# Samples' attention in the tail's first round, and the prompt's cache stores in the prompt's attention

## What was changed

`sa` enters in round 0 on GpSimd, ScalarE, TensorE and VectorE too; on SyncE three of its idle rounds go. The stores of `cmp_p`, `sel_p` and `win_p` leave `nsa_sp` and are issued in `at_sp`, ahead of the fourth tile's heads; the barrier behind `at` waits for them, where the tail's end did.

```diff
--- before.py
+++ after.py
@@ -1915,7 +1915,7 @@
                                  allow_slow_non_contiguous=True).then_inc(ml_zo_out, 16)
 
         def tail_end_sp(sp):
-            sp.wait_ge(outputs_stored, sp.due(outputs_stored, 16 * (12 + 27 + 3)))
+            sp.wait_ge(outputs_stored, sp.due(outputs_stored, 16 * (12 + 27)))
 
 
         def ml_begin_gp(gp, p):
@@ -2510,8 +2510,7 @@
             for g in range(2):
                 sp.eng.dma_start(swc[64 * g:64 * g + 64, :, 64 * g:64 * g + 64], I["nsa_wc"][0, :, g].rearrange("c d e -> d c e"),
                                  allow_slow_non_contiguous=True).then_inc(pool_weights_in, 16)
-            for _ in range(4):
-                yield
+            yield
             sp.wait_ge(vector_for_sync, sp.due(vector_for_sync))
             rows = lambda o: o.rearrange("t c g d -> t (c g d)")
             for name, c in (("cmp", 0), ("sel", 256)):
@@ -3097,9 +3096,6 @@
                                  allow_slow_non_contiguous=True).then_inc(pool_weights_in, 16)
             for i in range(2):
                 load_queries(sp, NQb[:, i], i * P, P, nq_in[i])
-            rows = lambda o: o.rearrange("t c g d -> t (c g d)")
-            sp.eng.dma_start(rows(O["cmp_p"][0, 0]), pR[0:TP, 256:512],
-                             allow_slow_non_contiguous=True).then_inc(outputs_stored, 16)
             for _ in range(NSA_LOADS + 4):
                 yield
             sp.wait_ge(vector_for_sync, sp.due(vector_for_sync))
@@ -3111,10 +3107,6 @@
                                      allow_slow_non_contiguous=True).then_inc(pooled_moved, 16)
             yield
             sp.wait_ge(vector_for_sync, sp.due(vector_for_sync))
-            sp.eng.dma_start(rows(O["sel_p"][0, 0]).rearrange("(i p) c -> p i c", p=P), NR[:, :, 0:256],
-                             allow_slow_non_contiguous=True).then_inc(outputs_stored, 16)
-            sp.eng.dma_start(rows(O["win_p"][0, 0]).rearrange("(i p) c -> p i c", p=P), NR[:, 4:8, 256:512],
-                             allow_slow_non_contiguous=True).then_inc(outputs_stored, 16)
             for _ in range(3):
                 yield
             for i in range(2, 8):
@@ -3438,6 +3430,13 @@
                     sp.wait_ge(heads_stored[0], 64)
                     sp.wait_ge(heads_stored[1], 32)
                     rows_of(sp, 0)
+                    rows = lambda o: o.rearrange("t c g d -> t (c g d)")
+                    sp.eng.dma_start(rows(O["cmp_p"][0, 0]), pR[0:TP, 256:512],
+                                     allow_slow_non_contiguous=True).then_inc(outputs_stored, 16)
+                    sp.eng.dma_start(rows(O["sel_p"][0, 0]).rearrange("(i p) c -> p i c", p=P), NR[:, :, 0:256],
+                                     allow_slow_non_contiguous=True).then_inc(outputs_stored, 16)
+                    sp.eng.dma_start(rows(O["win_p"][0, 0]).rearrange("(i p) c -> p i c", p=P), NR[:, 4:8, 256:512],
+                                     allow_slow_non_contiguous=True).then_inc(outputs_stored, 16)
                 sp.wait_ge(heads_out, sp.due(heads_out))
                 for g in range(2):
                     sp.eng.dma_start(mixT[512 + 256 * g:768 + 256 * g, i * P:(i + 1) * P].rearrange("(r d) c -> d r c", d=DH),
@@ -3445,6 +3444,7 @@
                                      allow_slow_non_contiguous=True).then_inc(heads_stored[i % 2], 16)
             sp.wait_ge(heads_stored[0], sp.due(heads_stored[0], 128))
             sp.wait_ge(heads_stored[1], sp.due(heads_stored[1], 128))
+            sp.wait_ge(outputs_stored, sp.due(outputs_stored, 16 * 3))
 
         def at_gp(gp):
             g_ = gp.eng
@@ -4243,7 +4243,7 @@
             for p in range(2):
                 for _ in alternate(3, lane(gp, p, rw_begin_gp, rw_make_gp, rw_chain_gp), lane(gp, p, ml_begin_gp, ml_make_gp, ml_chain_gp)):
                     pass
-            for _ in weave(lane(gp, 2, rw_begin_gp, rw_make_gp, rw_chain_gp), lane(gp, 2, ml_begin_gp, ml_make_gp, ml_chain_gp), chain(idle(3), sa_gp(gp)), chain(idle(NSA_FIRST), nsa_gp(gp))):
+            for _ in weave(lane(gp, 2, rw_begin_gp, rw_make_gp, rw_chain_gp), lane(gp, 2, ml_begin_gp, ml_make_gp, ml_chain_gp), sa_gp(gp), chain(idle(NSA_FIRST), nsa_gp(gp))):
                 pass
             eng.sem_inc(stage_ends, 1)
             eng.wait_ge(stage_ends, gp.met())
@@ -4262,7 +4262,7 @@
             for p in range(2):
                 for _ in weave(dense_act(act, 0, p + 1), alternate(3, lane(act, p, rw_begin, rw_make_act, rw_chain_act), lane(act, p, ml_begin_act, ml_make_act, ml_chain_act))):
                     pass
-            for _ in weave(lane(act, 2, rw_begin, rw_make_act, rw_chain_act), lane(act, 2, ml_begin_act, ml_make_act, ml_chain_act), chain(idle(3), sa_act(act)), chain(idle(NSA_FIRST + NSA_LOADS), nsa_act(act))):
+            for _ in weave(lane(act, 2, rw_begin, rw_make_act, rw_chain_act), lane(act, 2, ml_begin_act, ml_make_act, ml_chain_act), sa_act(act), chain(idle(NSA_FIRST + NSA_LOADS), nsa_act(act))):
                 pass
             stage_banks(act)
             eng.sem_inc(stage_ends, 1)
@@ -4294,7 +4294,7 @@
             for p in range(2):
                 for _ in weave(alternate(3, lane(pe, p, rw_begin_pe, rw_make_pe, rw_chain_pe), lane(pe, p, ml_begin_pe, ml_make_pe, ml_chain_pe)), dense_pe(pe, 0, p + 1)):
                     pass
-            for _ in weave(lane(pe, 2, rw_begin_pe, rw_make_pe, rw_chain_pe), lane(pe, 2, ml_begin_pe, ml_make_pe, ml_chain_pe), chain(idle(3), sa_pe(pe)), chain(idle(NSA_FIRST + NSA_LOADS), nsa_pe(pe))):
+            for _ in weave(lane(pe, 2, rw_begin_pe, rw_make_pe, rw_chain_pe), lane(pe, 2, ml_begin_pe, ml_make_pe, ml_chain_pe), sa_pe(pe), chain(idle(NSA_FIRST + NSA_LOADS), nsa_pe(pe))):
                 pass
             stage_banks(pe)
             eng.sem_inc(stage_ends, 1)
@@ -4325,7 +4325,7 @@
             for p in range(2):
                 for _ in weave(dense_dve(v, 0, p + 1), alternate(3, lane(v, p, rw_begin, rw_make_dve, rw_chain_dve), lane(v, p, ml_begin_dve, ml_make_dve, ml_chain_dve))):
                     pass
-            for _ in weave(lane(v, 2, rw_begin, rw_make_dve, rw_chain_dve), lane(v, 2, ml_begin_dve, ml_make_dve, ml_chain_dve), chain(idle(3), sa_dve(v)), chain(idle(NSA_FIRST + NSA_LOADS), nsa_dve(v))):
+            for _ in weave(lane(v, 2, rw_begin, rw_make_dve, rw_chain_dve), lane(v, 2, ml_begin_dve, ml_make_dve, ml_chain_dve), sa_dve(v), chain(idle(NSA_FIRST + NSA_LOADS), nsa_dve(v))):
                 pass
             stage_banks(v)
             eng.sem_inc(stage_ends, 1)
```

## What the kernel has to compute

```python
def _layer(x, W, st, is_prompt, page_table, mem):
    x = x + 0.5 * _swiglu(_rms_norm(x, g[0]), W['ffa_up'], W['ffa_down'])
    p = _rms_norm(x, g[1]) @ W['w_in']
    p_rw, p_ml, p_nsa = _split(p, [RW_SHIFT_COLS, ML_COLS, NSA_COLS])
    # RWKV7(p_rw), mLSTM(p_ml), NSA(p_nsa): three groups of heads
    # x += W_out [ all heads ];  x += MemXAttn(rms(x), mem);  x += 0.5 * SwiGLU_b(rms(x))

def _nsa(p, is_prompt, page_table, pool_cmp, pool_sel, win_prev, qk_g, wpos, wc, gate_b):
    ...
    kv_c = jnp.stack([sh(kc), sh(vc)], axis=2)
    kv_s = jnp.stack([_rms_norm(sh(ks), qk_g[2]), sh(vs)], axis=2)
    kv_w = jnp.stack([_rms_norm(sh(kw), qk_g[3]), sh(vw)], axis=2)
    ...
    ck, cv = _nsa_compress(kv_c_full, wpos, wc, qk_g[1])
    o_c, imp = _nsa_cmp_attend(q, qpos, ck, cv)
    idx = _nsa_select(imp, qpos, n_blocks)      # the best 8 blocks of 64
    o_s = _nsa_sel_attend(q, qpos, idx, kvb)    # attention over those blocks
    o_w = _nsa_win_attend(q, qpos, kv_all, pos0 - wb + jnp.arange(wb + T))
    o = gt[..., 0:1] * o_c + gt[..., 1:2] * o_s + gt[..., 2:3] * o_w
    return o, kv_c, kv_s, new_win               # the caches are outputs too
```

## The kernel as it stood

| | |
|---|---|
| time, median of 3 | 3846.75 us (3840.8 to 3846.99) |
| profiled execution, its own time | 3834.9 us |
| its span | 3833.1 us |
| TensorE busy | 3560.0 us (93%) |
| VectorE busy | 1296.2 us (34%) |
| ScalarE busy | 566.7 us (15%) |
| GpSimd busy | 180.6 us (5%) |
| mean granted TensorE clock | 0.945 of full speed |
| window load of the samples, 512 KB, issue to landing | 5.7 us (median) |

### Its profile

The page is one execution under the profiler, slowest core; times in us unless marked ns, Lnnn a source line. Parts: engine busy times, 40 slices in busy tenths (PEclk is TensorE's granted clock), DMA queues, the critical chain, the costliest instruction groups (busy, mean ns, idle before and its releaser), DMA issues. The chain is left out here.

```text
span 3833.1 us, 44328 instructions
## 1 busy us (share of the span) xinstructions
PE 3560.0 (93%) x18084; PEld 2310.8 (60%) x18084; DVE 1296.2 (34%) x3074; ACT 566.7 (15%) x1261; POOL 180.6 (5%) x282
## 2 busy tenths in 40 slices
PE   7999899999999999997986968988899999999998
PEld 4666565666567677665765734444565556656776
DVE  3444603223312223314543458743432122111111
ACT  1000011000010101012223426630110001000000
POOL 3111100000000000000001100000000000000000
PEclk8999999999999999997787869999999999999999
DMA  6565554232234332334435430031043332233443
GB/s 158 180 188 169 168 143 117 88 95 74 86 112 119 102 98 71 100 120 112 45 77 172 157 98 26 9 124 39 12 121 93 96 114 84 75 99 110 123 129 92
DMA packets 607237, 401.76 MB, mean 105 GB/s; under 512 B 90636, under 2 KB 584060, under 8 KB 602556
## 3 DMA queue, kind: packets, MB, share of 16 engines
q1 hardware_dynamic: 578956, 314.10, 30.0%
q0 software_dynamic: 13824, 67.12, 5.5%
q10 hardware_dynamic: 14256, 17.71, 1.3%
HBM read 367.95 MB, written 36.13 MB: 105 GB/s over the span
## 5 line engine op out<-in xcount | busy, mean ns | idle before, releaser
L412 PE MATMUL psum<-arena 128*128 128x384 f32 (+1 forms) x4224 | 1333.6, 473 | 20.7 <-DVE arena L547 11.8
L412 PEld LDWEIGHTS psum<-arena 128*128 128x128 f32 x4224 | 797.8, 191 | 487.1 <-issue 24.4
L422 PE MATMUL psum<-arena 128*128 128x384 f32 (+1 forms) x2112 | 662.1, 472 | 0.0
L422 PEld LDWEIGHTS psum<-arena 128*128 128x128 f32 x2112 | 399.9, 191 | 235.4 <-issue 4.8
L445 PE MATMUL psum<-arena 128*128 128x384 f32 (+3 forms) x816 | 271.0, 488 | 0.0
L561 DVE SCALAR_TENSOR_TENSOR arena<-arena,psum 128x384 f32<-128x384 f32 (+1 forms) x132 | 70.2, 532 | 582.7 <-ACT arena L499 582.5
L499 ACT ACTIVATE arena<-psum 128x384 f32<-128x384 f32 (+1 forms) x132 | 62.4, 472 | 1357.6 <-PE psum L412 1357.6
L577 DVE SCALAR_TENSOR_TENSOR arena<-psum,arena 128x384 f32<-128x384 f32 (+1 forms) x96 | 51.4, 535 | 506.7 <-PE psum L422 506.7
L570 DVE TENSOR_TENSOR arena<-psum,arena 128x384 f32<-128x384 f32 (+1 forms) x132 | 70.7, 535 | 423.1 <-PE psum L412 422.2
L445 PEld LDWEIGHTS psum<-arena 128*128 128x128 f32 (+1 forms) x816 | 153.1, 192 | 96.0 <-issue 19.2
L454 PE MATMUL psum<-arena 128*128 128x264 f32 (+3 forms) x576 | 136.8, 399 | 0.0
(11 more groups left out here) (557 smaller groups left out, 3274.2 us busy)
## 6 DMA issues: line engine op xcount, KB each, us to landing
arena<-in_ffa_up SPq DMA_DIRECT2D x132, 512.0 KB, 5.2
arena<-in_ffb_up SPq DMA_DIRECT2D x132, 512.0 KB, 5.2
arena<-in_ffa_down SPq DMA_DIRECT2D x48, 704.0 KB, 4.6
arena<-in_ffb_down SPq DMA_DIRECT2D x48, 704.0 KB, 4.5
arena<-in_w_in SPq DMA_DIRECT2D x27, 1024.0 KB, 5.8
arena<-in_w_in SPq DMA_DIRECT2D x9, 1056.0 KB, 5.9
pT<-arena ACTq DMA_DIRECT2D x32, 192.0 KB, 5.1
arena<-xs SPq DMA_DIRECT2D x2, 2176.0 KB, 19.3
```

The source lines that it names most:

```text
L412: ins = mm(b[:, 0:n], w[:, g, k], hC[:, k, 0:n], start=(k == 0), stop=(k == KD - 1))
L422: ins = mm(b[:, 0:n], w[:, k], actT[:, k, 0:n], start=(k == 0), stop=(k == FH - 1))
```

## Timing with the edit

The kernel now needs 0.8% more time.

| | before | after |
|---|---|---|
| time, median | 3846.87 us (3840.8 to 3849.02) | 3874.48 us (3872.17 to 3877.32) |
| profiled execution, its own time | 3834.9 us | 3872.23 us |
| its span | 3833.1 us | 3870.5 us |
| from SyncE's first load for the samples to the barrier behind the tail | 496.0 us | 531.8 us |

The ratio is 1.008, with a 95% interval of 1.0065 to 1.0096: slower by 27.6 us between the medians. The two profiled executions lie further apart (37.4 us), because that of before is a quick one of its kind. Outside the tail their spans agree: 3833.1 - 496.0 = 3337.1 and 3870.5 - 531.8 = 3338.7 us. So in these two executions all of it is in the tail, and the prompt's attention, which now has the stores, keeps its time.

What follows compares the result with a forecast made beforehand. The prediction took the kernel around the change to be bound by its rounds, each as long as its longest engine chain. Start +10, middle +8, end -5, stores -2 gave +11, raised to +14 us for risk: 3861 us, range 3835 to 3882.

Steps and rivals of the forecast that it cites:

- the two reasons that the forecast named: Start and middle of the tail: VectorE waits for the samples' loads, +10 us; TensorE waits for a window load, +8 us.
- the entry costs the hidden 6 us of recurrent work: Start of the tail: VectorE waits in round 0 for the samples' loads, delaying the recurrent lanes; net +10 us.
- a window load behind the selection lane's transfers: Middle of the tail: load needed two rounds earlier, queued on SyncE; round ends 13 us later, +8 us after catching up.
- three rounds fewer give 5 us at the end: End of the tail: of six rounds with only the samples' attention, in 12.5 us, three go; -5 us.
- the moved stores give 2 us: Stores of 2.5 MB leave the tail's transfers and hide in the prompt's attention; -2 us.
- The 3 us added for risk: Whole sum: raised from +11 to +14 us because the recurrent lanes start 17 us or more late.
- The opposite outcome: Tail: gather waits (11.9 us) and three 8.3 us rounds go, start costs under 10 us; about 3828 us, faster 0.22.

## Afterwards

### Why the prediction was right in direction and half the size

The change made the kernel 27.6 us slower (3846.87 to 3874.48 us, ratio 1.008, 1.0065 to 1.0096). The forecast was 3861 us, +14 us, within 3835 to 3882; the measured time lies in that range, at its upper half.

The main cause is the wait at the entry: 35.65 us in which VectorE stood idle. Each engine takes its instructions in one fixed order, and the samples' first step, now in round 0, waits on VectorE for small loads that are issued only after the last projection. Before, VectorE had done three rounds of the recurrent lanes by the time these loads were in; after, it waited and only then began them, 27.9 us late for round 2. With the samples' first four steps taken together in round 3, and all later rounds as in the change, the wait was gone, the kernel was 17.3 us slower than before (ratio 1.0051) where the change is 27.6 us slower (1.008), and the tail took 508.0 us for 531.8. The cleanest pair is on one chip, both with the window load issued early: without this repair 3872.66 us, with it 3855.87 us, 16.8 us less, and no run of one among those of the other. With the first two steps together in round 1 the wait was 26.0 us and the time 3869.51 us beside 3877.25 us for the change on the same chip; the intervals overlap, so that gain is only suggested.

The direction came out for the two reasons that the forecast named. The size came out at half, mainly because the entry was put too low.

Where the prediction took these steps:

- That the entry costs the hidden 6 us of recurrent work under the last projection and the 17 us of work that the recurrent lanes did during the loads, +10 us net: right in mechanism. The net of +10 us is the term that was mis-sized. It supposed that entering three rounds earlier gives most of it back to the samples. Up to round 13 the loss was 23.5 us, and 17 us of that went with the wait (115.1 to 98.0 us). The samples' first keys came 5.4 us sooner (1864.02 for 1869.46), but the recurrent lanes and the selection, which stand at fixed rounds, were 23.5 us late at round 13, and they run into the last rounds too.
- That a window load behind the selection lane's transfers holds TensorE, 13 us in that round and +8 us after catching up: right in mechanism, and near in size partly by luck. The forecast took the queue to be free at about 2046 us, as before; the whole block of transfers had moved with the late lanes, and the load left at 2080.3 us. The wait was 23.66 us where one of 11.88 us for a gather had been. The stretch from round 22 to 37 was 7.2 us longer, and with the load issued ahead of those transfers it took 126.4 us for 133.3; but with the stores alone moved, in the order of before, it took 131.0 us, so the comparison with before is loose by 5 us. In the whole time of the kernel this repair is not resolved (ratio 1.0077 for 1.008).
- That three rounds fewer give 5 us at the end: the last piece, with the samples alone, shrank by 4 us (12.4 to 8.4) and the stretch from round 49 on by 8.0 us, but not as a gain. The step failed in taking the rounds' work as gone: it moved. The last stretch lost 146 matmuls, and the stretch from round 13 to 22 had 90 more (1062 for 972), with 110.7 us of TensorE's time for 98.5, and became 14.2 us longer. In all six profiles with three rounds fewer this stretch took 120.2 to 128.7 us, in the two of the old order 111.0 and 112.6. The forecast had no term for it. With both waits repaired and three rounds fewer the kernel was still slower than before (1.0034, 1.0013 to 1.0055) and its tail 12.6 us longer. That the fuller rounds take back what the end gives fits all profiles, but no run removes them alone.
- That the moved stores give 2 us: with the stores alone moved the ratio was 0.9997 (0.998 to 1.0013). Nothing that can be measured.
- The 3 us added for risk named the right place, the late start of the recurrent lanes, but no sum led to them. The opposite outcome, put at about 3828 us, does not follow from its own terms: 11.9 us and three rounds of 8.3 us off, 10 us on, give about 3820 us. Of these the gather wait of 11.9 us did go, but the window wait took its place.

TensorE's clock has a part in the stretch from round 13 to 22. The mean granted clock there was 0.79 of full speed before and 0.70 after. With the entry repaired it was 0.79 again and the stretch took 120.2 us. At this equal clock the stretch was still 7.6 us longer than before, with 89 matmuls more: 2.8 us of it in TensorE's busy time (101.3 for 98.5) and the rest in its idle time. Among the runs with the same 1060 to 1062 matmuls the busy time goes roughly with the clock: 101.3 us at 0.79, 106.9 at 0.76 (the window load first), 107.0 at 0.74 (both repairs), 109.9 at 0.72 (the change once more), 109.0 at 0.71 (two steps together in round 1) and 110.7 at 0.70 (the change). The idle time does not; it is 15.6 to 19.7 us, so the lengths (120.2, 126.6, 126.4, 128.7, 124.7 and 126.8 us) are in no simple order. Why the clock was lower in one schedule than in another stays open. The Trainium skill, "TensorE: Matmul & The Clock Gate", Part 1, states two levels, 1.2 and 2.4 GHz, set by how busy the engine has been; the trace agrees: after the change eight matmuls of 128x128 took 1.94 us at 2126.45 us, right after an idle time of 9.58 us (granted clock 0.50 of full speed, the level of 1.2 GHz), and 1.09 us at 2111.77 us, in a busy stretch (1.00, the level of 2.4 GHz). In the timeline:

```profile
2111.77 1.09 PE L2677 MATMUL psum<-arena 128*128 128x128 f32 x8
...
2126.45 1.94 PE L2677 MATMUL psum<-arena 128*128 128x128 f32 x8 [9.58 <-ACT arena L2814]
```

The strict order is what turns one early wait into the delay of all lanes. The Trainium skill, "PSUM — Partial Sum Buffer", section "Engine vs sequencer instructions", says that the queues of ScalarE, VectorE and GpSimd are strict FIFO. The trace agrees: the inputs of the recurrent lanes' first step had been loaded early enough for it to start at 1759.8 us before the change, and after it the same step stood behind the wait until 1793.73 us.

What stays open: how the 12 us of the tail left after the repairs split between the fuller rounds, the four steps in a row at round 3, the shorter waits for gathers that remain, and the clock. No run took one of these away alone.

### What to carry to other kernels

In a weave of lanes on in-order engines, put the first step of a new lane where its loads are already in, not where there is a free round: every lane behind it in the order waits too. Count the work, not the rounds: the three rounds fewer gave 8.0 us at the end here, and the rounds that took up their work became longer, by more than that even with both waits repaired. And when a lane is shifted, list the transfers of all lanes in the issuing queue's order again, since a load that had slack may now stand behind a long batch of another lane; then look for what the engine would wait for next, because repairing a 23.7 us wait gave only 7 us in its stretch.

### What the runs showed of the hardware that was not expected

The stores of the recurrent states are slow for their size: after the change the four transfers of `C_s` and `n_s` (0.5 MB together) were issued from 2043.96 us on, and the lanes that waited for them were released at 2063.7 us, 19.7 us later (GpSimd idled 22.88 us for `out_n_s`). In this time the DMA engines were 0.85 busy and moved only 70 GB/s. From the first of these transfers to the release it was 27.9 us before the change, and 31.6 us with the window load ahead of them. The 38.5 us between the two window loads on SyncE's queue come from this and from the selection lane's loads behind it, which took until 2080.3 us to issue; two of them, 2.1 and 1.0 MB, are large, and the DMA engines then were 0.97 busy and moved 337 GB/s. Moving 2.5 MB of stores out of this part of the kernel changed nothing that could be measured.
